# A three-part block kernel: next quad's projection between this quad's products in the state-space stage, and a pipelined neighbourhood attention

### What is the reference?

```python
z = u @ w_in[i]
q, k, v, s_in, gates = jnp.split(z, splits, axis=-1)
y_attn = neighbourhood_attention(q, k, v, na_rpb[i]) @ w_attn_out[i]
y_ssm = s5_branch(s_in, ...) @ w_ssm_out[i]
...
def row_block(r):                        # neighbourhood_attention, one grid row
    sc = jnp.einsum('bchd,brcwhd->bhcrw', qr, kn) * scale + bias[None]
    pr = jax.nn.softmax(sc.reshape(...), axis=-1)
    return jnp.einsum('bhcrw,brcwhd->bchd', pr, vn)
...
y = d_skip * u                           # s5_branch; groups of 16 channels
for direction in range(2):
    y = y + s5_scan(u, ..., reverse=(direction == 1))
y = jax.nn.gelu(y)
y = y * jax.nn.sigmoid(y @ glu_w + glu_b)
```

### What was edited?

State-space stage: `project` and `by_steps` become functions; the next quad's projection is issued in two halves around the first direction's outputs, and its turning behind the second direction's. The second direction's states go to X1, its outputs and the turn back to X2; the projection and its turning use X0. The turned copy lies in Yg's memory instead of Yb's.

Neighbourhood stage: the hardware loop is unrolled to 64 units. Values of all heads are projected once, in pieces of 128 input rows, into all eight PSUM banks. Queries and keys of the next pair are projected in 32 steps of three matmuls, two steps in each unit, into two banks F. Keys and bias have two buffers. Scores take three banks for both heads, with the middle one shared by the tails, and the output one bank instead of two. The diff, cut to its core:

```diff
@@ -2405,217 +2405,309 @@
     R = 2 * NAH - 1
     scale = HD ** -0.5
     U = PAIRS * 2
+    HP = 4
+    UNITS = HP * U
+    HALF = KT * P
     with Stage(nc, "na") as s:
-        (w, wl), wh = s.both("w", [P, 3, KT, P]), s.sb("w_high", [P, 3, KT, P], F32R)
+        (w, wl), wh = s.both("w", [P, 2, 2 * HALF]), s.sb("w_high", [P, 2, 2 * HALF], F32R)
-        tb = s.sb("bias", [P, 2, SLOTS, GRID])
-        qT, kT, V = s.sb("qT", [P, 2, SEQ]), s.sb("kT", [P, SEQ]), s.sb("V", [P, TT, P])
+        tb = s.sb("bias", [P, 2, 2, SLOTS, GRID])
+        qT, kT, V = s.sb("qT", [P, 2, SEQ]), s.sb("kT", [P, 2, SEQ]), s.sb("V", [P, TT, NW])
-        S = [s.ps("S0", [P, SEQ]), s.ps("S1", [P, SEQ])]
-        T, O = s.ps("T", [P, SEQ]), s.ps("O", [P, 2, NW])
+        S, T, O, F = s.ps("S", [P, 3 * NW]), s.ps("T", [P, SEQ]), s.ps("O", [P, NW]), s.ps("F", [P, 2, NW])
...
+            for k in range(KT):
+                sp.dma_start(v_part(w, k), win[:, k, 2 * NW:3 * NW]).then_inc(v_in[k], 16)
...
+            bank = [F[:, 0], F[:, 1], S[:, 0:NW], S[:, NW:2 * NW], S[:, 2 * NW:], T[:, 0:NW], T[:, NW:], O[:]]
+            for k in range(KT):
+                pe.wait_ge(m["w_ready"], k + 1)
+                for t in range(TT):
+                    rows = slice(t * P, (t + 1) * P)
+                    pe.matmul(bank[t], uh[:, k, rows], v_part(wh, k), start=(k == 0), stop=False)
+                    pe.matmul(bank[t], uh[:, k, rows], v_part(wl, k), start=False, stop=False)
+                    mm = pe.matmul(bank[t], ul[:, k, rows], v_part(wh, k), start=False, stop=(k == KT - 1))
+                if k % 4 == 3:
+                    mm.then_inc(m["v_used"], 1)
...
+            def projections(i):
+                for n, (c, half) in enumerate(((1, 0), (0, 0), (0, 1), (1, 1))):
+                    cols = slice(half * NW, half * NW + NW)
...
                     for k in range(KT):
+                        at = slice(k * P, (k + 1) * P)
                         for a, b in ((wh, uh), (wh, ul), (wl, uh)):
+                            mm = pe.matmul(F[:, n % 2], part(a, i, c)[:, at], b[:, k, cols], start=(k == 0 and a is wh and b is uh),
+                                           stop=(k == KT - 1 and a is wl))
+                        if k == KT - 1:
+                            mm.then_inc(m["f_ps"], 1)
+                        yield
+
-                            for t in range(2):
-                                cols = slice(t * NW, (t + 1) * NW)
-                                pe.matmul(dst[:, cols], a[:, c, k], b[:, k, cols], start=(k == 0 and a is wh and b is uh),
-                                          stop=(k == KT - 1 and a is wl))
-                for t in range(TT):
-                    for k in range(KT):
-                        for a, b in ((uh, wh), (uh, wl), (ul, wh)):
-                            mm = pe.matmul(T[:, t * P:(t + 1) * P], a[:, k, t * P:(t + 1) * P], b[:, 2, k], start=(k == 0 and a is uh and b is wh),
-                                           stop=(k == KT - 1 and a is ul), skip_group_check=True)
-                mm.then_inc(m["qkv_ps"], 1)
-                pe.wait_ge(m["qkv_ps"], i + 1)
-                pe.sem_inc(m["w_used"], 1)
-                pe.wait_ge(m["q_sb"], i + 1)
-                pe.wait_ge(m["k_sb"], i + 1)
-                pe.wait_ge(m["v_sb"], i + 1)
-
+            def scores(g):
+                i, u = g // U, g % U
+                p, hh, row, n, slot = window(g)
...
+                if g >= 2:
+                    pe.wait_ge(m["m_set"], g - 1)
+                q, k0 = qT[:, hh, p * P:(p + 1) * P], row * GRID
+                main = k0 + (GRID if hh and n > NW else 0)
+                mm = pe.matmul(scores_of(hh, NW), q, kT[:, i % 2, main:main + NW], start=True, stop=True)
+                if n > NW:
+
+                    pe.wait_ge(m["m_set"], g)
+                    at, tail = (NW, k0 + NW) if hh == 0 else (2 * NW - GRID, k0)
+                    mm = pe.matmul(S[:, at:at + GRID], q, kT[:, i % 2, tail:tail + GRID], start=True, stop=True)
+                mm.then_inc(m["s_ps"], 1)
+
...
+            first = projections(0)
+            for _ in range(3 * KT):
+                next(first)
...
+            scores(0)
+            scores(1)
+            for _ in first:
+                pass
+            fill = iter(())
+            for g in range(UNITS):
+                i, u = g // U, g % U
+                p, hh, row, n, slot = window(g)
+                if u == 0:
+                    fill = projections(i + 1) if i + 1 < HP else iter(())
+                pe.wait_ge(m["p_sb"], g + 1)
...
+                for q in range(4):
+                    mm = pe.transpose(T[:, q * P:(q + 1) * P], pr[:, g % 2, q * P:(q + 1) * P], ident)
+                if n > NW:
+                    mm = pe.matmul(T[0:64, NW:NW + P], pr[:, g % 2, NW:n], ident, start=True, stop=True, skip_group_check=True)
+                mm.then_inc(m["pT_ps"], 1)
+                if g + 2 < UNITS:
+                    scores(g + 2)
+                next(fill, None)
+                pe.wait_ge(m["pT_a"], g + 1)
+                pe.wait_ge(m["pT_d"], g + 1)
+                if g:
+                    pe.wait_ge(m["y_sb"], g)
+                t0 = row * GRID // P
+                vc = slice(i * P, (i + 1) * P)
+                for q in range(4):
+                    mm = pe.matmul(O[:, 0:P], prT[:, g % 2, q], V[:, t0 + q, vc], start=(q == 0), stop=(q == 3 and n == NW))
+                if n > NW:
+                    mm = pe.matmul(O[:, 0:P], prT[:, g % 2, 4], V[:, t0 + 4, vc], start=False, stop=True)
+                mm.then_inc(m["o_ps"], 1)
+                next(fill, None)
...
+            def keys(i, half):
+                dve.wait_ge(m["f_ps"], 4 * i + 1 + 3 * half)
+                dve.tensor_copy(kT[:, i % 2, half * NW:half * NW + NW], F[:, half]).then_inc(m["k_sb"], 1)
...
+                if u == 0 and i:
+                    keys(i, 1)
+                if i + 1 < HP:
+                    if u == 4:
+                        keys(i + 1, 0)
+                    if u in (8, 9, 10, 11):
+                        if u == 8:
+                            dve.wait_ge(b_in[i + 1], 128)
+                        masked(i + 1, *parts[u - 8])
@@ -2831,7 +2923,7 @@
-        sT = Yb[:].rearrange("p (j c) -> p j c", j=L)
+        sT = Yg[:, :, :, :].rearrange("p j g o -> p j (g o)")
...
@@ -2887,19 +2979,28 @@
         def _(pe):
 
             pe.wait_ge(m["zeroed"], 1)
-            for i in range(Q):
+
+            def project(i, c):
                 pe.wait_ge(w_in[i % 2], 16 * (i // 2 + 1))
-                pe.wait_ge(m["q_done"], i + 1)
-                for c in range(2):
-                    cols = slice(c * NW, (c + 1) * NW)
-                    for k in range(KT):
-                        mm = pe.matmul(X[0][:, cols], w[:, i % 2, k], uT[:, k, cols], start=(k == 0), stop=(k == KT - 1))
-                mm.then_inc(m["f_ps"], 1)
+                cols = slice(c * NW, (c + 1) * NW)
+                for k in range(KT):
+                    mm = pe.matmul(X[0][:, cols], w[:, i % 2, k], uT[:, k, cols], start=(k == 0), stop=(k == KT - 1))
+                if c:
+                    mm.then_inc(m["f_ps"], 1)
+
+            def by_steps(i):
                 pe.wait_ge(m["f_sb"], i + 1)
                 for j in range(L):
                     mm = pe.transpose(X[0][:, j * P:(j + 1) * P], sT[:, j], ident)
                 mm.then_inc(m["s2_ps"], 1)
+
+            for i in range(Q):
+                if i == 0:
+                    project(0, 0)
+                    project(0, 1)
+                    by_steps(0)
                 pe.wait_ge(m["s2_sb"], i + 1)
+                pe.wait_ge(m["q_done"], i + 1)
                 for g in range(G8):
                     src = S2[:, g, :, :].rearrange("p l i -> p (l i)")
                     pe.matmul(X[1][:, g * P:(g + 1) * P], src, ident, start=True, stop=True, skip_group_check=True)
@@ -2933,13 +3034,13 @@
                     for c in range(2):
                         for g in range(G8):
                             r = slice(64 * (g % 2), 64 * (g % 2) + 64)
-                            mm = pe.matmul(X[2][r, c * NW + (g // 2) * P:c * NW + (g // 2 + 1) * P], Min[:, c, g // 2, r], src[:, g],
+                            mm = pe.matmul((X[2], X[1])[d][r, c * NW + (g // 2) * P:c * NW + (g // 2 + 1) * P], Min[:, c, g // 2, r], src[:, g],
                                            start=True, stop=True, skip_group_check=True)
                     mm.then_inc(m["v_ps"], 1)
 
                 def out_of_states(d):
                     pe.wait_ge(m["pad_sb"], i * 2 + d + 1)
-                    out = (X[3], X[0])[d]
+                    out = (X[3], X[2])[d]
                     first = (1, 0)[d]
                     for q in range(PQ):
                         for c in range(2):
@@ -2951,9 +3052,16 @@
                 pe.wait_ge(m["ur_sb"], i + 1)
                 into_states(0)
                 maps(1)
```

(258 more changed lines are left out.)

24 lines of the change are left out of this document (9 added, 15 removed).

### What does the profiler show before the change?

The page is one execution under the profiler, slowest core; times in us unless marked ns, Lnnn a source line. Parts: engine busy times, 40 slices in busy tenths (PEclk is TensorE's granted clock), DMA queues, the critical chain, the costliest instruction groups (busy, mean ns, idle before and its releaser), DMA issues. The chain is left out here.

```text
span 4694.3 us, 44174 instructions
## 1 busy us (share of the span) xinstructions
PE 3804.4 (81%) x16964; PEld 2824.0 (60%) x16964; DVE 1504.4 (32%) x2443; ACT 799.8 (17%) x1184; POOL 892.7 (19%) x543
## 2 busy tenths in 40 slices
PE   5968888744999499999923665999897999999976
PEld 3536777534444388877721443777564788877754
DVE  1124555662111431112257662233101231111244
ACT  0123333310111400001110111232101100001121
POOL 0002222011110233223302002010122323223310
PEclk7988999865999799999966887999998999999988
DMA  5015000411999411112111001110211211112111
GB/s 184 23 22 233 10 10 1 163 66 35 346 364 364 164 46 54 45 36 85 45 54 32 15 11 41 26 39 12 54 40 58 81 54 45 45 45 76 45 42 53
DMA packets 356736, 371.26 MB, mean 79 GB/s; under 512 B 66278, under 2 KB 294901, under 8 KB 356086
## 3 DMA queue, kind: packets, MB, share of 16 engines
q1 hardware_dynamic: 341160, 312.85, 21.2%
q0 software_dynamic: 9792, 35.55, 2.1%
q10 hardware_dynamic: 5648, 20.97, 1.1%
HBM read 302.02 MB, written 64.95 MB: 78 GB/s over the span
## 5 line engine op out<-in xcount | busy, mean ns | idle before, releaser
L2179 PE MATMUL ffn_in_acc<-uT_halves,ffn_in_w_high 128*128 128x512 f32 x1344 | 523.7, 390 | 0.0
L2180 PE MATMUL ffn_in_acc<-hT_halves,ffn_in_w_high 128*128 128x512 f32 x1344 | 522.9, 389 | 0.0
L2124 PE MATMUL ffn_in_acc<-uT_halves,ffn_in_w_halves 128*128 128x512 f32 x1408 | 429.0, 389 | 0.0
L2325 PE MATMUL ffn_out_acc<-uT_halves,ffn_out_w_high 128*128 128x512 f32 x704 | 279.1, 396 | 43.9 <-POOL ffn_out_w_halves L2280 29.3
L2124 PEld LDWEIGHTS ffn_in_acc<-uT_halves,ffn_in_w_halves 128*128 128x128 f32 x1408 | 264.3, 188 | 55.0
L2217 DVE TENSOR_TENSOR ffn_in_scaled<-ffn_in_acc,ffn_in_rms 128x1024 f32<-128x1024 f32 x44 | 53.9, 1225 | 729.6 <-PE ffn_in_acc L2124 729.5
L2180 PEld LDWEIGHTS ffn_in_acc<-hT_halves,ffn_in_w_high 128*128 128x128 f32 x1344 | 252.3, 188 | 52.8 <-issue 0.5
L2179 PEld LDWEIGHTS ffn_in_acc<-uT_halves,ffn_in_w_high 128*128 128x128 f32 x1344 | 252.3, 188 | 52.7 <-issue 0.5
L2326 PE MATMUL ffn_out_acc<-uT_halves,ffn_out_w_high 128*128 128x512 f32 x704 | 277.9, 395 | 0.0
L1565 PE MATMUL moe_gu<-moe_w_gate_up,moe_xT 128*128 128x512 f32 x512 | 227.6, 598 | 2.3 <-ACT moe_xT L1608 2.3
L2329 PE MATMUL ffn_out_acc<-uT_halves,ffn_out_w_halves 128*128 128x512 f32 x704 | 220.3, 394 | 0.0
(11 more groups left out here) (648 smaller groups left out, 6885.3 us busy)
## 6 DMA issues: line engine op xcount, KB each, us to landing
moe_w_gate_up<-in_moe_w_gate_dram SPq DMA_DIRECT2D x32, 1024.0 KB, 7.9
moe_w_gate_up<-in_moe_w_up_dram SPq DMA_DIRECT2D x32, 1024.0 KB, 12.6
moe_w_down<-in_moe_w_down_dram SPq DMA_DIRECT2D x32, 1024.0 KB, 11.1
y_rows<-squares SPq DMA_DIRECT2D x6, 4096.0 KB, 33.7
ffn_in_w<-in_ffn_w_gate_dram SPq DMA_DIRECT2D x44, 512.0 KB, 4.2
ffn_in_w<-in_ffn_w_up_dram SPq DMA_DIRECT2D x44, 512.0 KB, 5.4
ffn_out_w<-in_ffn_w_down_dram SPq DMA_DIRECT2D x44, 512.0 KB
y_rows<-moe_y ACTq DMA_DIRECT2D x32, 512.0 KB, 7.7
```

The lines of the kernel that those rows point to most:

```text
L2124: mm = pe.matmul(acc[:, j, q, cols], ww[:, j, k], src[:, kk, cols], start=first, stop=last)
L2179: pe.matmul(acc[:, j, q, cols], wh[:, j, k], high[:, kk, cols], start=(kk == 0), stop=False)
L2180: pe.matmul(acc[:, j, q, cols], wh[:, j, k], low[:, kk, cols], start=False, stop=False)
L2325: pe.matmul(acc[:, q, cols], wh[:, j, f, o], ah[j][:, f, cols], start=first and f == 0, stop=False, skip_group_check=True)
```

### How fast was the old version?

| what | value |
|---|---|
| median of 3 runs | 4690.48 us (4690.4 to 4694.99) |
| the profiled execution's own time, and its span | 4696.06 us, 4694.3 us |
| PE, DVE, ACT, POOL busy | 81%, 32%, 17%, 19% of the span |
| mean granted TensorE clock | 0.903 |
| state-space stage: projections of its four quads begin | 2529.3 to 2755.4 us |
| one quad, second projection to third | 2605.64 to 2680.53 us: 74.9 us |
| in it: end of projection to first product of the turned groups | 2619.64 to 2623.35 us |
| neighbourhood stage, first instruction to last | 2887.0 to 3303.1 us |
| its second head pair: projection of queries and keys, of values, units | 3008.22, 3030.11, 3051.5 to 3105.82 us |

### What did the forecast say?

The prediction took both stages as chains crossing engines, shortened where TensorE waits or repeats work. State-space 64 us plus neighbourhood 85 us (42, 13 and 30) saves 149 us, giving 4541 us, 8 in 10 between 4515 and 4580.

### What happened to the run time?

Faster: a run takes 3.8% less time than it did.

The kernel after takes 4516.82 us (median of four runs, 4514.31 to 4517.23) against 4692.73 us before (4690.4 to 4696.8): a ratio of 0.9623, 95% interval 0.9606 to 0.964, or 176 us less. The forecast was 4541 us, or 149 us less. The profiled execution took 4516.5 us.

What follows compares the result with a forecast made beforehand.

Steps and rivals of the forecast that it cites:

- VectorE goes directly from one direction to the other, and the projection stands around the outputs: State-space stage: VectorE passes straight between directions, TensorE projects the next quad in two 7 us parts around outputs; 64 us saved.
- a period of about 55 us: State-space stage: a quad's period falls from 74.9 us to about 55 for two quads, 52 for the last.
- TensorE's order sets the second outputs: State-space stage: TensorE's own order sets when the second direction's outputs start, a little behind VectorE's 22 us.
- Values once for all heads, 43.8 us: Neighbourhood stage: values in 192 matmuls of 512 columns take 43.8 us once instead of 4*21.4; 42 us saved.
- First matmul 13 us earlier: Neighbourhood stage: value weights come in pieces, so the first matmul stands some 13 us earlier than behind its 39.70 us wait.
- Projections fill gaps, copies and boundaries, three times 8, and 6 at the ends: Neighbourhood stage: the next pair's projections fill the units' gaps, copies and boundaries; three times about 8, plus 6, saves 30 us.
- TensorE's 48.2 busy us in the units: Neighbourhood stage: of the 54.3 us that a head pair's units take before the change, TensorE is busy 48.2.
- The single output bank and the shared score bank cost little: Neighbourhood stage: fewer output and score banks should cost little, since VectorE is busy 25.0 us of 54.6.
- The slower end, TensorE at the lower clock through the new neighbourhood stage: Neighbourhood stage: 1.2 GHz over roughly 300 us of TensorE work adds 198 us, giving 4739 us; slower by over 0.2%: 0.03.

### Why was the prediction right, and where it was small?

The main cause of the 176 us is that in both stages the engines no longer stand still between one block and the next, since TensorE's next projection is issued before the current block ends; in the neighbourhood stage the values are also projected once, in wide products, and started earlier. By the traces the state-space stage gives 78.3 us: VectorE waited for TensorE 25 of the 75 us of a period, and now it does not wait. With only the next quad's projection put back behind the outputs the kernel took 4553.18 us, 36.4 more. The neighbourhood stage gives 96.7 us: 40.6 by projecting the values of all heads once, 16.2 by an earlier first product, 30.3 by projecting the next pair before the current one ends, and the remaining 9.6 at the stage's two ends. With the neighbourhood stage changed alone the kernel took 4593.09 us, 100.6 less than before; no run took the four terms of that stage apart. The forecast gave 85 us to the neighbourhood stage and 64 to the state-space stage, so the saving was 27 us short (149 of 176). The time was 24 us too long, and the measured 4516.8 us lies only 1.8 us inside the lower end of the stated range, 4515 us.

*VectorE goes directly from one direction to the other, and the projection stands around the outputs: right.* VectorE passes on in 0.15 us instead of 7.83, and a quad's period fell from 74.9 to 49.8 us. With the projection put back behind the outputs, and the rest kept, it was 64.4 us. So 14.6 us of a period come from the projection's place, the filled idle time included. The other 10.5 are the direct passage, 7.7 of them, and by the traces about 3 us of a shorter wait ahead of the first direction (11.73 instead of 14.84 us), as the turning of the next quad is also done before the Toeplitz products; the two were not run apart.

*The step that missed: "a period of about 55 us" was laid out with the old durations of the outputs, 5.68 and 6.46 us.* They were long because TensorE came to them from idle time at a granted clock of 0.64 and 0.57. Behind half a projection they run at 1.00 and take 3.62 us each, 4.9 us less in a quad, and 55 becomes 50. A run of the kernel before with unused products in that idle time showed this apart from the reordering: the outputs took 3.72 us, and the kernel 12.8 us less. The last quad after the change has no projection to place. There the outputs took 6.64 and 6.1 us at 0.55 and 0.60, and the quad 52.3 us (2688.54 to the end of its outputs at 2740.83), where the forecast, with the long outputs, had said 52. The Trainium skill, "TensorE: Matmul & The Clock Gate", section "Loop structure matters more than you think", says: "Whether your matmuls stay warm is determined by your loop nest". The traces agree: the same line's products took 3.62 or 6.64 us in one kernel, by what stood before them. The two periods with a projection gained 5 us each beyond the forecast and the first quad 3, which is 13 of the 14 us missing in this stage.

*TensorE's order sets the second outputs: right by 0.3 us, but it does not set the period.* The second outputs start 0.3 us behind VectorE's last copy. Over the period, VectorE is busy 47.3 of 49.9 us and never waits more than 0.21 us, while TensorE waits for it 0.96 us. VectorE's work is the bound, with TensorE less than 1 us behind. As an estimate from these rows, shortening VectorE's work alone can give about 1 us of a period; beyond that TensorE's own chain has to become shorter too.

*Values once for all heads, 43.8 us: right.* They took 45.0 us (2811.8 to 2856.8), the first of them at the slower clock. Before they took four times 21.4 us, 85.6: 192 products of 128 columns in each pair stood 0.111 us apart, and now 192 products of 512 columns in all stand 0.234 us apart. *First matmul 13 us earlier: 16.2,* since the first product stands 5.1 us into the stage instead of 21.3.

*Projections fill gaps, copies and boundaries, three times 8, and 6 at the ends: the sizes were small, and the word "gaps" was wrong.* A pair without its values took 76.2 us and now takes 66.1, so 10.1 less; the ends gave 9.6. Fifteen intervals between units took 43.7 to 44.3 us before, and 42.6 in the last pair after, which has nothing to interleave: the units were nearly full. With all projections in one piece near the pair's end, a pair took 66.7 us, and the kernel 4519.92 us, 3.1 us more, which is within the noise. The gain is the pair's boundary: copies, first scores and first maxima are made while the last pair's units still run. TensorE's 48.2 busy us in the units, whose ends are modelled, were no floor either: the units' own share of a pair is now 66.1 - 21.9 = 44.2 us. *The single output bank and the shared score bank cost little: right,* as the units of the last pair did not become longer.

*The slower end, TensorE at the lower clock through the new neighbourhood stage: it did not come.* The granted clock there was 0.97 during the values and 1.00 in the units.

### What carries over to other kernels?

A duration read behind idle time is not a duration for the same products behind work: when a change closes a gap in front of TensorE, take the duration from a stretch with granted clock 1.00. Before crediting interleaving, compare a loop's inner intervals with its boundary. If the inside is already full, issuing the next block in one piece before the current one ends is worth nearly as much (66.7 us a pair against 66.1 here). After an overlap, sum the other engine's work in one period, as it may be the next bound: here VectorE's 47.3 us of work stand in a period of 49.9.

### What did the runs show of the hardware?

Extra, useless products made the kernel faster: 76 of them in idle time took 12.8 us off (8 to 20 by the interval). But the gain was partly given back. The granted clock for the products of the turned groups fell from 1.00 to 0.70 in the second quad, and they took 5.1 us instead of 3.6, although the idle times just in front of them, 1.10 and 1.54 us, were the same as before. In the first quad of that same kernel, behind the same two idle times, it was 1.00. And with the projection behind the outputs, outputs behind idle times of 1.69 and 2.74 us took 5.22 and 5.41 us, at a granted clock of 0.71 and 0.68. So the idle time just ahead does not tell the clock alone. What else counts was not isolated.
